# One more block of the memory projection behind the output projection, and the start of the MLP's up projection taken in other pieces and another order

### What does this kernel compute?

```python
u = rms_norm(h, ln_mix_pre[l])
hq, hf, hi, hg, aq, ak, av = jnp.split(u @ w_in[l], split_at, axis=-1)
o_rec = hgrn2_mixer(hq, hf, hi, hg, lb_all[l], hgrn_norm[l])        # 8 heads
o_att = dilated_attention_mixer(aq, ak, av)                         # 8 heads
mixed = jnp.concatenate([o_rec, o_att], axis=-1) @ w_out[l]         # 2048 x 2048
h = h + rms_norm(mixed, ln_mix_post[l])
y = conv_gated_mlp(rms_norm(h, ln_ffn_pre[l]), w_up[l], conv_w[l], conv_b[l], w_down[l])
...
mkv = rmsnorm(mem, mem_norm_g[l]) @ w_mem_kv[l]                     # second block, of other inputs
```

### What does the change do?

One of the memory blocks (head 6's) leaves the heads and runs behind the output projection as a fourth fill block; `mixers_head` is unrolled for head 6 as well, and the banks' parity is swapped from there to the fill blocks. VectorE's order in the residual is changed: the next quarter is scaled before the present one is split, and the next quarter's sum comes behind the present block's `lo`. The first two up blocks take half of the features and then two quarters, instead of four quarters. GpSimd adds the four quarters of squares of `h1` to one, and the two halvings that are left go to VectorE (`dve_halve`).

```diff
-G_OUT, U_OUT = 61, 61
-G_FILL, U_FILL = 77, 77
+G_OUT, U_OUT = 60, 60
+G_FILL, U_FILL = 76, 76
...
-            def mixers_head(i, before, memory=True):
-
-                start, u = G_MIX - 2, U_MIX + i * 8 - 2
-                evac(u, 0)
+            def mixers_head(i, before, memory=True, behind=0):
+
+                start, u = G_MIX - 2 - behind, U_MIX + i * 8 - 2 - behind
+                evac(u, behind)
...
-            with act.Fori(0, HEADS - 3) as n:
+            with act.Fori(0, HEADS - 4) as n:
                 chain.enter(n, 1)
                 mixers_head(n + 2, n + 1)
-                chain.leave(HEADS - 3)
-            mixers_head(HEADS - 1, HEADS - 2, memory=False)
+                chain.leave(HEADS - 4)
+            mixers_head(HEADS - 2, HEADS - 3, memory=False)
+            mixers_head(HEADS - 1, HEADS - 2, memory=False, behind=1)
             attention_turned(HEADS - 1)
...
-            evac(U_FILL, 1)
-            hi(G_FILL, 0, 0, 3)
-            split_h1(0)
-            square_h1(0)
-            evac(U_FILL + 1, 0)
-            hi(G_FILL, 0, 0, 4)
-            split_h1(1)
-            square_h1(1)
-            evac(U_FILL + 2, 1)
-            hi(G_FILL, 0, 0, 5)
-            split_h1(2)
-            split_h1(3)
-            square_h1(2)
-            square_h1(3)
+            for c in range(QUARTERS):
+                evac(U_FILL + c, c % 2)
+                hi(G_FILL, 0, 0, c + 3)
+                split_h1(c)
+                square_h1(c)
             ln_ahead()
...
+            def dve_halve(t, ready, done):
+
+                dve.wait_ge(*event(ready))
+                link(dve.tensor_tensor(t[:, 0:2, :], t[:, 0:2, :], t[:, 2:4, :], ALU.add))
+                dve.tensor_tensor(acc[:, :], t[:, 0, :], t[:, 1, :], ALU.add).then_inc(event(done)[0], 1)
...
                 gate_made(i)
+                if not memory and not behind:
+                    lo(start, i, 8, 9)
...
-            def h1_made(c):
-                scaled_by_norm(mixed, c)
-                residual(mixed, c, "h1_made")
 
...
-            h1_made(0)
-            split_h1(0)
-            add(U_FILL, 1, dst=mkv[:, 0, :])
-            lo(G_FILL, 0, 0, 3)
-            h1_made(1)
-            split_h1(1)
-            add(U_FILL + 1, 0, dst=mkv[:, 1, :])
-            lo(G_FILL, 0, 0, 4)
-            h1_made(2)
-            h1_made(3)
-            split_h1(2)
-            split_h1(3)
-            add(U_FILL + 2, 1, dst=mkv[:, HEADS - 1, :])
-            lo(G_FILL, 0, 0, 5)
+            scaled_by_norm(mixed, 0)
+            residual(mixed, 0, "h1_made")
+            for c, kept in enumerate((0, 1, HEADS - 2, HEADS - 1)):
+                if c < QUARTERS - 1:
+                    scaled_by_norm(mixed, c + 1)
+                add(U_FILL + c, c % 2, dst=mkv[:, kept, :])
+                split_h1(c)
+                lo(G_FILL, 0, 0, c + 3)
+                if c < QUARTERS - 1:
+                    residual(mixed, c + 1, "h1_made")
             link(dve.memset(upb[:, :, 0:2], 0.0))
 
 
...
                         lo(G_UP, 0, 4, 3)
+                        dve_halve(mixed, "h1_sum", "h1_halved")
                         add(u + 2, 0)
                         lo(G_UP, 0, 4, 4)
                         lo(G_UP, 0, 4, 5)
...
             for c in range(1, QUARTERS):
                 pool.wait_ge(*step("h1_sq", c + 1))
-                link(pool.tensor_tensor(mixed[:, quarter(0), :], mixed[:, quarter(0), :], mixed[:, quarter(c), :], ALU.add))
-            halve(mixed, KT // QUARTERS, acc[:, :], "h1_sum")
+                ins = pool.tensor_tensor(mixed[:, quarter(0), :], mixed[:, quarter(0), :], mixed[:, quarter(c), :], ALU.add)
+                if c < QUARTERS - 1:
+                    link(ins)
+            ins.then_inc(event("h1_sum")[0], 1)
...
                 else:
-                    last_block(start, i, u, 0)
+                    last_block(start, i, u, behind)
...
-            with pe.Fori(0, HEADS - 3) as n:
+            with pe.Fori(0, HEADS - 4) as n:
                 mixers_head(n + 2, n + 1)
-            mixers_head(HEADS - 1, HEADS - 2, memory=False)
+            mixers_head(HEADS - 2, HEADS - 3, memory=False)
+            mixers_head(HEADS - 1, HEADS - 2, memory=False, behind=1)
...
             await_block(G_FILL, 0, 0, 0, U_FILL)
-            cells(G_FILL % NS, 1, xs_mem, range(KT // 2), closes=False)
+            cells(G_FILL % NS, 0, xs_mem, range(KT // 2), closes=False)
             column_sums(ps_a, [acc[:, :]], lambda n: step("mixed_acc", KT), "mixed_summed")
-            cells(G_FILL % NS, 1, xs_mem, range(KT // 2, KT), opens=False).then_inc(w_used, 1)
-            whole(G_FILL, 0, 0, 1, U_FILL + 1, 0, xs_mem)
-            whole(G_FILL, 0, 0, 2, U_FILL + 2, 1, xs_mem)
-
-
-            for c in range(QUARTERS):
+            cells(G_FILL % NS, 0, xs_mem, range(KT // 2, KT), opens=False).then_inc(w_used, 1)
+            for j in range(1, 4):
+                whole(G_FILL, 0, 0, j, U_FILL + j, j % 2, xs_mem)
+
+
+            for part in (slice(0, KT // 2), quarter(2), quarter(3)):
                 for j, bank in enumerate(wide_banks):
-                    if c == 0:
+                    if part.start == 0:
                         pe.wait_ge(w_lo, G_UP + j + 1)
-                    ins = cells((G_UP + j) % NS, bank, act_a, range(KT)[quarter(c)], opens=c == 0, closes=c == QUARTERS - 1,
+                    ins = cells((G_UP + j) % NS, bank, act_a, range(KT)[part], opens=part.start == 0, closes=part.stop == KT,
                                 ready=None if j else lambda c: pe.wait_ge(s("xs_u"), c + 1))
-                    if c == QUARTERS - 1:
+                    if part.stop == KT:
                         ins.then_inc(w_used, 1)
             pe.wait_ge(w_lo, G_UP + 3)
-            pe.wait_ge(out_free, U_FILL + 4)
+            pe.wait_ge(out_free, U_UP + 1)
             cells((G_UP + 2) % NS, 0, act_a, range(KT)).then_inc(w_used, 1)
             pe.wait_ge(w_lo, G_UP + 4)
-            pe.wait_ge(out_free, U_FILL + 5)
+            pe.wait_ge(out_free, U_UP + 2)
             cells((G_UP + 3) % NS, 1, act_a, range(3 * KT // 4), closes=False)
-            column_sums(ps_b, [acc[:, :]], lambda n: event("h1_sum"), "h1_summed")
+            column_sums(ps_b, [acc[:, :]], lambda n: event("h1_halved"), "h1_summed")
...
-    mix = np.delete(mix, [7, 15, 8 * HEADS - 1], axis=0)
+    mix = np.delete(mix, [7, 15, 8 * HEADS - 9, 8 * HEADS - 1], axis=0)
...
```

More of the change, by code:

```diff
@@ L299, in build @@
             ("squares_added", ("x_sum", "h1_sum", "mem_sum", "uc_sum", "usq_sum")),
-            ("vector_made", ("wfg_ready", "z_abs", "usq_ready", "cs_ready")),
+            ("vector_made", ("h1_halved", "wfg_ready", "z_abs", "usq_ready", "cs_ready")),
             ("scalar_made", ("z_exp", "z_ln", "cl_sig", "h4_last_sq")),
@@ L585, in mixers_head @@
                 attention_turned(before)
-                evac(u + 1, 1)
+                evac(u + 1, 1 - behind)
                 hi(start, i, 8, 4)
@@ L589, in mixers_head @@
                 attention_out(before)
-                evac(u + 2, 0)
+                evac(u + 2, behind)
                 hi(start, i, 8, 5)
                 inverse_root(var[:, :], (s("var_ready"), before + 1), s("o_norm"))
-                evac(u + 3, 1)
+                evac(u + 3, 1 - behind)
                 hi(start, i, 8, 6)
                 recurrence_out(before)
-                evac(u + 4, 0)
+                evac(u + 4, behind)
                 hi(start, i, 8, 7)
                 turned(vtok, "i_turned", "vtok_ready", i)
-                evac(u + 5, 1)
+                evac(u + 5, 1 - behind)
                 hi(start, i, 8, 8)
@@ L603, in mixers_head @@
                     cross(i)
-                evac(u + 6, 0)
+                evac(u + 6, behind)
                 if memory:
@@ L611, in mixers_head @@
                 if memory:
-                    evac(u + 7, 1)
+                    evac(u + 7, 1 - behind)
                     hi(start, i, 8, 10)
@@ L632, in _ @@
             for j in range(4):
-                evac(U_OUT + j, (j + 1) % 2)
+                evac(U_OUT + j, j % 2)
                 hi(G_OUT, 0, 0, j + 3)
@@ L636, in _ @@
                 for j in range(4):
-                    evac(U_OUT + 4 + 4 * i + j, (j + 1) % 2)
+                    evac(U_OUT + 4 + 4 * i + j, j % 2)
                     hi(G_OUT + 4, i, 4, j + 3)
@@ L1164, in second_head, with mixers_head @@
                 gate_made(1)
[L1166 to L1169, removed]
+            def mixers_head(i, before, memory=True, behind=0):
+                start, u = G_MIX - 2 - behind, U_MIX + i * 8 - 2 - behind
+                add(u, behind)
+                scaled(u, behind, hfx[:, :], "hf_lin")
                 lo(start, i, 8, 3)
@@ L1172, in mixers_head @@
                 decay_made(i)
-                add(u + 1, 1)
-                scaled(u + 1, 1, hqx[:, :], "hq_lin", factor=0.5)
+                add(u + 1, 1 - behind)
```

(76 more changed lines are left out.)

### What does the profiler show before the change?

How to read it: one execution, slowest core, us unless ns; L and a number is a source line. 1 busy time by engine, 2 the same in 40 slices (tenths; PEclk the granted TensorE clock), 3 DMA queues, 4 the chain that set the end, 5 groups by cost and what they waited for, 6 DMA issues and landing times.

```text
span 1798.6 us, 29903 instructions
## 1 busy us (share of the span) xinstructions
PE 1773.9 (99%) x10326; PEld 1553.8 (86%) x10326; DVE 1260.0 (70%) x1560; ACT 943.8 (52%) x1253; POOL 647.8 (36%) x631
## 2 busy tenths in 40 slices
PE   9999999999999999999999999999999999999997
PEld 7888888888878888888888888888888888888886
DVE  6876767665588877777777644444887688888754
ACT  5644444445366555555555533334655567665532
POOL 4733344454744333211111322222253255561032
PEclk9999999999999999999999999999999999999999
DMA  8444444445555555555555455556455444444453
GB/s 312 171 152 164 163 161 163 167 164 211 187 211 187 187 187 187 188 188 190 192 192 193 160 191 192 187 186 212 166 191 199 158 170 174 168 163 154 175 187 117
DMA packets 50429, 326.57 MB, mean 182 GB/s; under 512 B 5712, under 2 KB 6352, under 8 KB 17744
## 3 DMA queue, kind: packets, MB, share of 16 engines
q1 hardware_dynamic: 49808, 323.86, 50.6%
q10 hardware_dynamic: 576, 2.11, 0.3%
HBM read 323.85 MB, written 2.10 MB: 181 GB/s over the span
## 4 chain that ended last, share of the span: by engine, by line
PE 88%; DVE 5%; issue 4%; ACT 2%; POOL 1%; DMA 1%; SPq 0%; ACTq 0%; DVEq 0%; POOLq 0%
PE ps L1759 54%; PE ps L1760 28%; PE ps_lev L1834 2%; DVE wlo L943 1%; DMA stage<-in_w_a 1%; POOL mixed L1679 1%; ACT whi L440 1%; PE ps_t L1788 1%; PE ps_sc L1798 1%; PE ps_t L2082 0%; DVE x_in L1238 0%; DVE fs L1490 0%; PE bank_a L1803 0%; DVE tmp L949 0%; DVE y L1235 0%
## 5 line engine op out<-in xcount | busy, mean ns | idle before, releaser
L1759 PE MATMUL ps<-act_a,whi 128*128 128x512 f32 x3072 | 1077.2, 394 | 2.8 <-DVE wlo L943 1.4
L943 DVE TENSOR_TENSOR wlo<-stage,whi 128x2048 fp32r<-128x2048 f32 (+1 forms) x316 | 706.8, 2237 | 248.5 <-ACT whi L440 244.8
L1760 PE MATMUL ps<-act_a,wlo 128*128 128x256 f32 x3072 | 858.8, 280 | 0.0
L1759 PEld LDWEIGHTS ps<-act_a,whi 128*128 128x128 f32 x3072 | 576.9, 188 | 129.8 <-DVE wlo L943 2.0
L440 ACT ACTIVATE whi<-stage 128x2048 fp32r<-128x2048 f32 (+1 forms) x316 | 569.1, 1802 | 123.1 <-DMA stage<-in_w_down 104.2
L1760 PEld LDWEIGHTS ps<-act_a,wlo 128*128 128x128 f32 x3072 | 576.9, 188 | 0.3
L1759 PE MATMUL ps<-big,whi 128*128 128x512 f32 x1584 | 551.8, 393 | 4.1 <-DVE big L1344 2.6
L1760 PE MATMUL ps<-big,wlo 128*128 128x256 f32 x1584 | 442.7, 280 | 0.0
L1759 PEld LDWEIGHTS ps<-big,whi 128*128 128x128 f32 x1584 | 297.4, 188 | 71.4 <-issue 2.9
L447 ACT ACTIVATE small<-ps 128x256 f32<-128x256 f32 x247 | 94.2, 381 | 473.0 <-PE ps L1760 473.0
L1760 PEld LDWEIGHTS ps<-big,wlo 128*128 128x128 f32 x1584 | 297.3, 188 | 0.1
(11 more groups left out here) (354 smaller groups left out, 1360.5 us busy)
## 6 DMA issues: line engine op xcount, KB each, us to landing
stage<-in_w_a SPq DMA_DIRECT2D x166, 1024.0 KB, 4.8
stage<-in_w_b SPq DMA_DIRECT2D x87, 1024.0 KB, 4.8
stage<-in_w_down SPq DMA_DIRECT2D x64, 704.0 KB, 4.0
stage<-in_w_a SPq DMA_DIRECT2D x8, 256.0 KB, 9.6
mem_raw<-in_memT SPq DMA_DIRECT2D x1, 2048.0 KB, 9.3
mem_again<-in_memT SPq DMA_DIRECT2D x1, 2048.0 KB, 9.2
x_in<-in_xT ACTq DMA_DIRECT2D x3, 512.0 KB, 8.7
x_in<-in_xT SPq DMA_DIRECT2D x3, 512.0 KB, 7.2
```

The lines of the kernel that those rows point to most:

```text
L943: dve.tensor_tensor(wlo[:, slot, part], stage[:, slot, part], whi[:, slot, part].bitcast(F32), ALU.subtract).then_inc(w_lo, 1)
L1759: pe.matmul(dst, whi[:, slot, c * P:(c + 1) * P], act, start=start, stop=False)
L1760: return pe.matmul(dst[:, T:2 * T], wlo[:, slot, c * P:(c + 1) * P], act[:, 0:T], start=False, stop=stop)
```

### What were the times without the change?

| | |
|---|---|
| time, median of 3 | 1800.48 us (1800.24 to 1801.56) |
| the profiled execution's own time | 1800.38 us |
| its span | 1798.6 us |
| granted TensorE clock, mean | 0.998 |
| TensorE busy | 1773.9 us, 99% |
| TensorE weight loads | 1553.8 us, 86% |
| VectorE busy | 1260.0 us, 70% |
| ScalarE busy | 943.8 us, 52% |
| GpSimd busy | 647.8 us, 36% |
| TensorE, from the start of one product (two matmuls) to the next's, in the steady output projection | 0.347 us; 16 products of a block, 5.55 us |
| VectorE, `h` times gain minus high part (line 1247), four tiles | 1.68 us |
| VectorE, `add` of a fill block (line 949) | 0.42 us |
| VectorE, `mixed` times the norm (line 1235), a quarter; `h` plus that (line 1238) | 1.23 us; 1.22 us |

### Did it help?

About level: a run takes 0.27% less time than it did.

| | before | after |
|---|---|---|
| time, median of 9 | 1800.71 us (1800.24 to 1804.55) | 1796.98 us (1795.67 to 1798.58) |
| ratio to before | | 0.9973, 95% interval 0.9965 to 0.9981 |
| the profiled execution's own time | 1800.38 us | 1795.67 us |
| its span | 1798.6 us | 1793.9 us |
| TensorE busy | 1773.9 us | 1772.6 us |

The medians differ by 3.7 us, the two profiled executions by 4.7 us.

A forecast was written before the change was run, and what follows sets the result against it. The kernel was taken as bound by TensorE, so only its waits count: 5.5 us lost before, less 1.6 us still lost, is 3.9 us won, giving 1796.7 us, with a range from 1794.8 to 1799.6 us.

The forecast's parts named there:

- cost little in the heads: Head 6 loses the memory block covering its chain of small steps; given little, as head 7, built so, shows no wait.
- the strongest counter-case: Shorter, unrolled head 6 opens 2 us waits in two heads; fourth low part, late beside GpSimd, another 2 us: 1802 us.
- one wait of 1.4 us: TensorE ends the first up block's first half at 525.7 us; the second's low part is done at 527.0.
- The term for what is left: Loss remaining after the change, at the second up block's low part: some 1.4 us wait, in all about 1.6 us.
- The old loss: Four TensorE waits where the change acts, 4.8 us, plus some tenths for each restart: 5.5 us in all.
- both terms of the sum: Whole loss before, 5.5 us, less the 1.6 us still lost at the second up block's low part: 3.9 us won.
- the halving of the sum on VectorE: GpSimd's three sums end near 541.5 us, VectorE's two small adds by 542.7, TensorE asks at 545.2: no wait.
- allowed the low part 4.38 us: Third up block's low part, even stretched to 4.38 us beside GpSimd, is there in time, so no wait.

### Why was the prediction right, and where it was off?

The kernel was forecast at 1796.7 us, as 3.9 us of TensorE's waiting gone, and measured at 1796.98 us. The main cause is the one that was named: TensorE is busy nearly all the time, the change takes none of its work away, and it removes three of its four waits around the first residual, 4.8 us of idle time in all before (1.6, 0.8, 1.4 and 1.0 us) against one of 1.07 us after. From the column sum of `mixed` to that of `h1` the kernel took 41.18 us with three blocks of the memory projection in between, and 42.10 us with four; with 5.55 us for a block, 4.63 us are gone there, and every later event stands 4.7 us earlier.

**The block's move.** It was said to shift 5.55 us of TensorE's work behind the output projection and to cost little in the heads. The column sum of `mixed` came 5.51 us earlier and the heads have no new wait; nor has the fourth up block's low part, for which the strongest counter-case (1802 us) feared one. With the block's move alone, 2.4 us of the stretch's 4.63 us came; with everything but the move, about 1.9 us by the executions in which the clock stayed up. Together that is nearly the whole gain, so the move and the rest act mostly side by side: the block gives VectorE time, the new order and the half use it better.

**What is left.** The prediction put one wait of 1.4 us at the low part of the second up block's weights (the remainder behind their rounded high part, which VectorE makes and TensorE needs). It is there, at 1.07 us. That low part was forecast for 527.0 us on the old time scale, 521.5 us on the new one, and was ready at 521.34. The term for what is left was 1.6 us with the restart; the start that came 1.07 us late by the profile's idle time costs about 1.2 us, from 520.17, where the next product was due, to 521.40 us.

**What was there before.** The old loss, waits and restarts, was put at 5.5 us. The stretch's 4.63 us and the 1.2 us that are left make it 5.8 us. So the mechanism was right, and both terms of the sum were mis-sized to the same side: 3.9 us against 4.6 us. (Taken from the median of 1800.48 us, 3.9 us give 1796.6, and the forecast stood 0.1 us above that.) The next points show how the median hides that.

**The parts of the change.** The half in place of two quarters is worth 1.4 us: with four quarters the same wait is 2.45 us long. VectorE's order is worth 1.8 us: with the old one alone put back, TensorE waited 0.91 us for the bank of the fourth memory block, 0.73 us for the second low part and 0.71 us for the third. In the old order VectorE idled 0.58 us before each quarter's split (`h1` cut into its high and low parts), waiting for ScalarE; the new one puts the next quarter's scaling there. The two don't add up to 3.2 us: from the block's move alone to the whole change the stretch shrank by 2.2 us (44.30 to 42.10), and under the old order the half, with VectorE's halving, gave only 0.4 us (44.30 to 43.90).

The prediction counted the halving of the sum on VectorE among what makes the sum timely. It was timely (ready at 537.3, asked for at 539.54 us), but with the halving back on GpSimd it still was: the same stretch, 42.11 us. GpSimd's last add took 0.74 us there, started 0.21 us ahead of a low part of VectorE, where before it had started 0.02 us behind one and taken 2.86 us. Once the rest had moved, that part of the change was free of effect. The Trainium skill, page "SBUF — State Buffer", section "Who interferes with whom", tells of a pair of ports that VectorE and GpSimd share and that whichever starts first holds for its whole instruction. The traces agree, in both directions: before, the third up block's low part started 0.17 us behind GpSimd's sums and took 4.38 us, the first of the sums 2.41 us; after, it started 0.16 us ahead of them and took 2.28 us, the first sum 4.40 us. The prediction had allowed the low part 4.38 us. By that it would have been ready at 529.05 us, still ahead of the third up block's start at 529.83 us, so the kernel didn't depend on this turn.

**Clock and median.** The prediction left out that the clock differs between executions. TensorE idles for 1.9 us near 93 us, and behind that the granted clock stood at 0.50, the 1.2 GHz level, in three of eight profiled executions of this kernel and its variants and at 1.00 in the others; one where it fell reached the sum of `mixed` 2.4 us later. Six of the nine executions of the kernel after have a mean clock of 0.997 or 0.996, and their median, 1796.98 us, is one of them, while the median of before lies in its quick group near 1800.5 us. That is why the medians differ by 3.7 us and the profiled executions by 4.7 us. In a second set, with ten executions of the kernel after and nineteen of the one before, the medians differed by 4.0 us, the executions at 0.998 by 4.5 us. That the forecast of 3.9 us met the median's 3.7 us so closely is luck, as two errors offset each other: 0.7 us more of waiting was won, and the median shows 0.9 us less than what was won.

**Why each part alone seems worth little.** With the block alone the median was 1799.91 us, with all the rest alone 1799.65 us, against 1800.58 us: 0.7 and 0.9 us, together less than half of the whole. Each alone gathers the old short waits into one of 2.1 or 2.4 us. Behind the 2.4 us wait the clock is seen at 0.50 for over 2 us, which cost 1.7 us; with four quarters in the whole change, behind a wait of 2.45 us, it is seen again and cost 1.6 us. That last profiled execution had a fall near 93 us as well, and a mean clock of 0.995. Nine of the thirty executions of these three kernels have that mean (four, two and three of ten), and none of the 87, their clock known, of the kernels without a wait of over 2 us. For the 2.1 us wait only such means and the times (up to 1802.42 us) speak; its profiled execution shows no fall. The whole change leaves a wait of 1.07 us and none of its nineteen executions lies above 1798.66 us. Eleven of these nineteen have a clock below 0.998, of before eighteen of forty-nine. Where the clock fell in those eleven no trace shows, as both profiled ones kept it; their times fit the stretch near 93 us, which the change doesn't touch. Whether the share differs from before's by more than chance stays open.

### What carries over to other kernels?

Where one engine is busy all the time, list its few waits and walk the feeding engine's queue instruction by instruction through the new order: that gave the place of the remaining wait to 0.2 us. Moving independent work of the busy engine into the place where it waits costs nothing where it came from only if nothing waits there once it is gone; check that in the trace. One wait of some 2.4 us can cost more than several short ones of the same sum, as the clock may fall behind it, so compare executions at the same mean clock before judging a part of a microsecond.

### What did the hardware show beyond that?

- The granted clock fell to 0.50 behind idle stretches of only 1.9 to 2.5 us of TensorE, in part of the executions: near 93 us (1.9 us idle) and behind waits of 2.39 and 2.45 us in two runs; behind the two waits products then started 0.64 us apart, not 0.347, for about 3 us, and near 93 us the clock stayed at 0.50 for 6 us and more. It was not seen behind the 2.11 us and 1.64 us waits of the profiled executions with the block alone and of before, or the 1.07 us wait of after. The Trainium skill, page "TensorE: Matmul & The Clock Gate", section "What's actually happening", describes a gate with the two levels of 1.2 and 2.4 GHz, set by how busy TensorE has been, and effects that vary from run to run. The traces agree on both.
- Which of VectorE and GpSimd starts first, by less than 0.2 us, decides whether a low part takes 2.28 or 4.38 us. With the old order put back alone it was 4.39 us again, started 0.17 us behind. An add of GpSimd, 128x256 float32, took 0.74 us started 0.21 us ahead of a low part and 2.86 us started 0.02 us behind one. Its three sums of 128x1024 took 11.22 to 11.30 us in six of eight runs, two of the three at 4.3 to 4.4 us beside low parts; in the other two, where only one of them was held up, they took 9.3 and 9.4 us.
